# Score banks in pairs for every tile, tile 0's input in halves, and the last down projection in two passes, in an eight-core encoder layer

## What was changed

- All tiles are in `FAST`, and the bonuses of six streams have new values.
- `WRITTEN` names for each chunk the use in which its bfloat16 copy is stored.
- Tile 0's input is loaded in two halves around the first weights; the first two units of gate products wait for the first half alone. The sample's input and the weights of slots 1 to 4 come after POOL's memsets.
- Tile 1's input and tile 0's residual are loaded at the end of tile 0's gate and up products.
- The last down projection runs the prompt's first pair of blocks and the sample first, then the second pair in a pass of its own, with its weights loaded again; norms of that tile go pair by pair, the sample's first.
- In the scheduling model, a few landing times are new, among them that of the sample's starting sums (`sio`).

```diff
-FAST = (ORDER[0], LAST)
+FAST = ORDER
...
-WRITTEN = {"gu1": (1, 2, 3), "dn1": (1, 2, 3), "win": (1, 2, 3), "wout": (1, 2, 3), "wq": (1, 2, 3), "wo": (1, 2, 3), "gu2": (1, 2), "dn2": (1, 2), "wk": (9,), "wv": (9,)}
+WRITTEN = {
+    "gu1": (1, 2, 3, 1, 2, 3, 1, 2, 3, 1, 2, 3, 1, 2, 3, 1, 2, 3, 1, 2, 3, 1),
+    "dn1": (1, 2, 3, 3, 3, 2, 3, 2, 3, 1, 2),
+    "win": (1, 2, 3, 1, 2, 3, 1, 2, 3, 1),
+    "wout": (1, 2, 3, 1),
+    "wq": (1, 1, 1, 3),
+    "wo": (1, 2, 3, 1),
+    "gu2": (1, 2, 1, 2, 2, 2, 1, 2, 1, 2, 1, 2, 1, 2, 1, 2, 1, 2, 1, 2, 1, 2),
+    "dn2": (1, 2, 1, 2, 1, 2, 1, 2, 1, 2, 1),
+    "wk": (9,), "wv": (9,),
+}
...
+PLACED = ((30, ('consts',)), (100, ('setup',)), (219, ('xf', 0)), (219, ('x1',)))
...
-        return [("dn", f, t, i) for i in range(4 * (21 + dn_pairs(f, t)))]
+        return [("dn", f, t, i) for i in range(4 * (21 + dn_pairs(f, t)) if (f, t) != (2, LAST) else 8 * NFC + 4)]
...
-        for t in (before, SMP) if before == LAST else (before,):
-            units += [("lna", 3, t)] + [(v, 3, t, b) for b in range(blocks(t)) for v in ("lng", "lnb")]
+        for t in (SMP, before) if before == LAST else (before,):
+            for pr in range(pairs(t)) if t == LAST else (None,):
+                units += [("lna", 3, t) + (() if pr is None else (pr,))] + [(v, 3, t, b) for b in (range(blocks(t)) if pr is None else (2 * pr, 2 * pr + 1)) for v in ("lng", "lnb")]
...
+def dn_steps(f, t, i):
+
+    if (f, t) == (2, LAST):
+        first = 4 * NFC + 4
+        steps = [(0, i, (t, 0)), (1, i - 4, (SMP, 0))] if i < first else [(0, i - first, (t, 1))]
+    else:
+        steps = [(pr, i - 4 * pr, dn_part(f, t, pr)) for pr in range(dn_pairs(f, t))]
+    last = len(steps) - 1
+    return [(pr, lin, v, vp, pr == last) for pr, lin, (v, vp) in steps if 0 <= lin < 4 * NFC]
...
 BONUS = {
     "mid": (0.2, 0.15, 0, 0.15, 0.1, 0.05, 0.05, 0.6, 0.15),
-    "norm": (0, 0.05, 0.1, 0.15, 0.4, 0.3, 0.2, 0.3, 0),
-    "head": (0.4, 0, 0.15, 0.2, 0.2, 0.4, 0.05, 0.4, 0.1),
-    "gate": (0, 0.3, 0, 0, 0, 0, 0.3, 0, 0.4),
-    "smp": (0.05, 0.3, 0, 0.4, 0, 0.05, 0.15, 0.2, 0.15),
-    "mem": (0.15, 0.1, 0.3, 0.3, 0.05, 0.3, 0.1, 0.05, 0),
+    "norm": (0, 0.1, 0.1, 0, 0.4, 0.3, 0.2, 0.3, 0.4),
+    "head": (0.4, 0.05, 0.15, 0.2, 0.2, 0.4, 0.05, 0, 0),
+    "gate": (0, 0.1, 0.4, 0.1, 0, 0, 0.3, 0, 0.2),
+    "smp": (0.3, 0.3, 0.3, 0.4, 0, 0.3, 0.15, 0.3, 0),
+    "mem": (0.1, 0.15, 0, 0.1, 0.15, 0.3, 0.4, 0.05, 0.1),
 }
...
         elif u[0] == "sp":
-            self.done[("sio", u[1])] = self.at(("sic", u[1])) + 3.0
+            self.done[("sio", u[1])] = self.at(("sic", u[1])) + 9.0
...
-    clock.done[("xT", ORDER[0])] = 16.5
-    clock.done[("xT", SMP)] = 18.0
-    clock.dma = 7.0
+    clock.done[("xT", ORDER[0])] = 13.0
+    clock.done[("xT", SMP)] = 17.0
+    clock.dma = 7.5
...
-                        if f == 1:
+                        if f == 1 and (t, fc, part) == (ORDER[0], 0, "g") and step < 2:
+                            pe.wait_ge("xTa")
+                        elif f == 1:
                             pe.wait_ge("xT", t)
...
-                    if unit == ("gu", 1, 0, 12, "g", 0):
+                    if kind == "x1":
                         load_x(1)
...
+            e.dma_start(out=xb[0][:, 0:4, :], in_=xpT[0][:, 0:4, :]).then_inc(*M.landed("xca", ("xTa",)))
             load_weights(0)
-            load_x(0)
-            load_x(SMP)
-            for i in range(1, NSLOT):
-                load_weights(i)
+            e.dma_start(out=xb[0][:, 4:8, :], in_=xpT[0][:, 4:8, :]).then_inc(*M.landed("xc0", ("xT", 0)))
             e.memset(biasL[:, :], 0.0)
...
             e.memset(vS[:, 0:8, :, 128:129], 1.0).then_inc(*M.inc("sample_p", ("pool_init",)))
+            load_weights(1)
+            load_x(SMP)
+            for i in range(2, NSLOT):
+                load_weights(i)
```

More of the change, by code:

```diff
@@ L169, in dense_units @@
         if p < 0:
-            units[100:100] = [("setup",)]
-            units[30:30] = [("consts",)]
-        units += ([("xf", after)] if after < 2 else []) + dn(1, after)
+            units += dn(1, after)
+            for at, u in sorted(PLACED, reverse=True):
+                units[at:at] = [u]
+        else:
+            units += ([("xf", after)] if after < 2 else []) + dn(1, after)
     return units
@@ L331, in work_of @@
         return Work([("y", u[1] - 2)])
-    if k in ("consts", "setup", "xf"):
+    if k == "setup":
+        return Work([("constants",)], 0.0, [("DVE", 3.0, None)])
+    if k in ("consts", "x1", "xf"):
         return Work()
@@ L362, in work_of @@
             deps.append(("gain", f, t))
[L363 to L366, removed]
+        for pr, lin, v, vp, last in dn_steps(f, t, i):
+            if True:
                 q, fc = lin // NFC, lin % NFC
-                v, vp = dn_part(f, t, pr)
                 if v == SMP:
@@ L375, in work_of @@
                     acquire.append(("dn%d" % f, lin // 8))
-                release += lin % 8 == 7 and pr == last
+                release += lin % 8 == 7 and last
                 if fc == NFC - 1:
@@ L380, in work_of @@
     if k == "lna":
-        _, gi, t = u
+        gi, t = u[1:3]
         last = {0: ("bns", 1, t, pairs(t) - 1), 3: ("bns", 2, t, pairs(t) - 1), 1: ("bns", "wout", t, pairs(t) - 1), 2: ("bns", "wo", t, pairs(t) - 1)}[gi]
-        return Work([last], 0.0, [("DVE", 0.2 * blocks(t) + 0.2, None), ("POOL", POW, ("lnr", gi, t))])
+        if len(u) > 3:
+            last = ("bns", 2, t, u[3])
+        return Work([last], 0.0, [("DVE", 0.2 * blocks(t) + 0.2, None), ("POOL", POW, ("lnr",) + u[1:])])
     if k == "lng":
         _, gi, t, b = u
-        return Work([("lnr", gi, t)] + ([("gainS", gi)] if t == SMP and gi in (1, 2) else []), 0.0, [("DVE", 1.3, u)])
+        return Work([("lnr", gi, t) + ((b // 2,) if (gi, t) == (3, LAST) else ())] + ([("gainS", gi)] if t == SMP and gi in (1, 2) else []), 0.0, [("DVE", 1.3, u)])
     if k == "lnb":
@@ L625, in follow @@
     def follow(self, u, end):
[L627 to L630, removed]
+        if u[0] == "consts":
+            self.done[("constants",)] = self.other(end, 1.5) + 8.0
         elif u[0] == "wk_":
@@ L636, in follow @@
             self.other(end, 0.25)
-        elif u[0] == "gu" and u[1:] == (1, 0, 12, "g", 0):
+        elif u[0] == "x1":
             self.done[("xT", 1)] = max(end + 12.0, self.other(end, 2.0))
@@ L950, in xn_of, with norm_blocks @@
             return xn[f][n % 2], (xn_freed[f][n - 2] if n >= 2 else None)
+        def norm_blocks(unit):
+            return list(range(blocks(unit[2]))) if len(unit) < 4 else [2 * unit[3], 2 * unit[3] + 1]
         def norm_set(gi, t):
@@ L1093, in dense @@
                         _, f, t, u = unit
-                        for pr in range(dn_pairs(f, t)):
-                            if 0 <= u - 4 * pr < 4 * NFC:
-                                down(unit, f, t, u - 4 * pr, pr)
+                        for step in dn_steps(f, t, u):
+                            down(unit, f, t, *step)
                     elif kind == "lnc":
@@ L1116, in gate_up_sample, with down @@
                 op.then_inc(*M.inc(name[0] + "_s", *names))
-            def down(unit, f, t, lin, pr):
+            def down(unit, f, t, pr, lin, v, vp, last):
                 q, fc = lin // NFC, lin % NFC
-                v, vp = dn_part(f, t, pr)
                 h = hT if v < SMP else hS1 if f == 1 else hS2
@@ L1135, in down @@
                     names.append(("dn", f, v, q, vp))
-                if lin % 8 == 7 and pr == dn_pairs(f, t) - 1:
+                if lin % 8 == 7 and last:
                     names.append(done_with(unit, i))
@@ L1660, in norm_stats @@
             def norm_stats(unit, key):
[L1661 to L1665, removed]
+                gi, t = unit[1:3]
+                f, blks = norm_set(gi, t), norm_blocks(unit)
+                dve.wait_ge("bns", f, *key, blks[-1] // 2)
+                for b in blks:
                     op = e.bn_aggr(out=mv[f][:, b, :], in_=st6[f][:, b, :, :].rearrange("p a s -> p (a s)"))
-                op.then_inc(*M.inc("norm_v%d" % f, ("bna", gi, t)))
-                dve.wait_ge("bna", gi, t)
-                e.tensor_scalar(out=rs[f][:, 0:NB], in0=mv[f][:, 0:NB, 1], scalar1=EPS_DN, scalar2=None, op0=ALU.add).then_inc(*M.inc("norm_v%d" % f, ("lnv", gi, t)))
+                op.then_inc(*M.inc("norm_v%d" % f, ("bna", *unit[1:])))
+                dve.wait_ge("bna", *unit[1:])
+                bs = slice(blks[0], blks[-1] + 1)
+                e.tensor_scalar(out=rs[f][:, bs], in0=mv[f][:, bs, 1], scalar1=EPS_DN, scalar2=None, op0=ALU.add).then_inc(*M.inc("norm_v%d" % f, ("lnv", *unit[1:])))
             def norm_of(unit):
@@ L1678, in norm_centre @@
                 f, x, gain = norm_of(unit)
-                dve.wait_ge("lnr", gi, t)
+                dve.wait_ge("lnr", gi, t, *((b // 2,) if (gi, t) == (3, LAST) else ()))
```

(8 more changed lines are left out.)

## The program it belongs to

```python
def trunk_layer(x, k_past, v_past, mem_k, mem_v, layer_idx, p):
    x = post_norm(x, swiglu_half(x, p['ffn1_w_gu'], p['ffn1_w_down']), p['ln1_g'], p['ln1_b'])
    z = x @ p['w_in']
    q, k, v, gu, gv = jnp.split(z, [512, 1024, 1536, 2048], axis=-1)
    ...
    a = diff_attention(q, k_all, v_all, q_start, lam)     # 4 heads x 2 maps, ALiBi, chunk-causal
    ...                                                   # a is normalised for each head
    g_out, v_rows = spatial_gating(gelu(gu), gelu(gv), ...)
    mix = jnp.concatenate([a, g_out], axis=-1) @ p['w_out']
    x = post_norm(x, mix, p['ln2_g'], p['ln2_b'])
    x = post_norm(x, cross_attention(x, mem_k, mem_v, p['cross_wq'], p['cross_wo']), ...)
    x = post_norm(x, swiglu_half(x, p['ffn2_w_gu'], p['ffn2_w_down']), p['ln4_g'], p['ln4_b'])
    return x, k, v, v_rows

def swiglu_half(x, w_gu, w_down):
    gate, up = jnp.split(x @ w_gu, 2, axis=-1)
    return 0.5 * ((silu(gate) * up) @ w_down)
```

## The kernel as it stood

| | before |
|---|---|
| median of 3 executions | 3243.51 us (3238.0 to 3244.09) |
| the profiled execution's own time | 3246.67 us |
| its span, slowest core (core 3) | 3245.1 us |
| spans of all cores | 3208.7 to 3245.1 us |
| PE busy | 3073.8 us (95%) |
| DVE busy | 1661.8 us (51%) |
| ACT busy | 1045.1 us (32%) |
| mean DMA rate of the core | 179 GB/s |

### Profiler output for the unedited kernel

How to read it: one execution, slowest core, us unless ns; L and a number is a source line. 1 busy time by engine, 2 the same in 40 slices (tenths; PEclk the granted TensorE clock), 3 DMA queues, 4 the chain that set the end, 5 groups by cost and what they waited for, 6 DMA issues and landing times.

```text
span 3245.1 us, 62786 instructions; the slowest of 8 cores (3208.7 to 3245.1 us)
## 1 busy us (share of the span) xinstructions
PE 3073.8 (95%) x23380; PEld 1963.2 (60%) x23380; DVE 1661.8 (51%) x3413; ACT 1045.1 (32%) x1584; POOL 255.6 (8%) x411
## 2 busy tenths in 40 slices
PE   7897788999999999999999999999999999989996
PEld 3564565475656656575765766556665657546755
DVE  3244534556444645437447664466644464455653
ACT  1024223422145232552243331542314422563210
POOL 1011101110000000000012011010100000000000
PEclk9999989999999999999999999999999999999998
DMA  9996888899897654447588997777845464525643
GB/s 166 200 184 139 174 202 179 173 198 240 207 224 177 185 184 146 146 122 229 157 203 191 237 225 202 202 167 216 204 153 156 131 214 153 154 70 181 205 144 104
DMA packets 178607, 579.68 MB, mean 179 GB/s; under 512 B 21250, under 2 KB 34692, under 8 KB 172936
## 3 DMA queue, kind: packets, MB, share of 16 engines
q1 hardware_dynamic: 131976, 439.59, 41.8%
q0 software_dynamic: 46336, 136.08, 27.2%
HBM read 624.22 MB, written 87.43 MB: 219 GB/s over the span
## 4 chain that ended last, share of the span: by engine, by line
PE 82%; DMA 12%; DVE 2%; ACT 2%; issue 2%; SPq 1%; POOL 0%; DVEq 0%; POOLq 0%; ACTq 0%
PE psa L1085 22%; PE psa L1130 11%; PE psd L1085 11%; PE pso L1178 5%; PE psd L1130 5%; PE pso L1166 4%; PE pss L1166 4%; PE pso L1321 4%; PE pss L1178 3%; PE pss L1302 2%; PE pso L1085 2%; PE pso L1130 2%; DMA sb_ring<-w_gu 1%; PE pso L1345 1%; DMA scr_gu<-sb_ring 1%
## 5 line engine op out<-in xcount | busy, mean ns | idle before, releaser
L1085 PE MATMUL psa<-sb_xb,sb_ring 128*128 128x512 bf16 x3480 | 841.5, 380 | 17.9 <-DMA sb_xb<-xpT 17.7
L1130 PE MATMUL psa<-sb_ring,sb_hT 128*128 128x256 bf16 x3432 | 531.5, 274 | 10.7 <-DVE sb_r L1652 4.4
L1085 PEld LDWEIGHTS psa<-sb_xb,sb_ring 128*128 128x128 bf16 x3480 | 324.3, 98 | 354.7 <-issue 27.7
L1085 PE MATMUL psd<-sb_xb,sb_ring 128*128 128x512 bf16 x1824 | 456.5, 384 | 8.8 <-DVE sb_sg L1699 4.6
L1130 PEld LDWEIGHTS psa<-sb_ring,sb_hT 128*128 128x128 bf16 x3432 | 332.6, 98 | 53.9 <-issue 12.8
L1130 PE MATMUL psd<-sb_ring,sb_hT 128*128 128x256 bf16 x1628 | 305.9, 273 | 0.0
L1085 PEld LDWEIGHTS psd<-sb_xb,sb_ring 128*128 128x128 bf16 x1824 | 171.5, 99 | 191.6 <-issue 21.6
L1489 ACT ACTIVATE sb_sg<-psa 128x512 f32<-128x512 f32 x217 | 129.4, 597 | 450.4 <-PE psa L1085 447.4
L1699 DVE SCALAR_TENSOR_TENSOR sb_sg<-sb_sg,psa 128x512 f32<-128x512 f32 x217 | 148.8, 686 | 244.7 <-ACT sb_sg L1489 244.4
L1704 DVE TENSOR_TENSOR sb_hT<-psa,sb_sg 128x512 bf16<-128x512 f32 x218 | 150.0, 688 | 124.2 <-PE psa L1085 123.1
L1489 ACT ACTIVATE sb_sg<-psd 128x512 f32<-128x512 f32 x118 | 70.7, 599 | 405.9 <-PE psd L1085 405.9
(11 more groups left out here) (366 smaller groups left out, 3939.5 us busy)
## 6 DMA issues: line engine op xcount, KB each, us to landing
sb_ring<-scr_gu SPq DMA_DIRECT2D x276, 512.0 KB, 4.4
sb_ring<-scr_dn SPq DMA_DIRECT2D x139, 512.0 KB, 4.3
sb_ring<-w_gu POOLq DMA_DIRECT2D x76, 512.0 KB, 8.3
sb_gb<-lng SPq DMA_DIRECT2D x32, 1024.0 KB, 8.1
sb_ring<-scr_win SPq DMA_DIRECT2D x61, 512.0 KB, 5.2
scr_gu<-sb_ring SPq DMA_DIRECT2D x44, 512.0 KB, 6.5
sb_ring<-w_dn POOLq DMA_DIRECT2D x37, 512.0 KB, 8.6
sb_r<-xp SPq DMA_DIRECT2D x32, 512.0 KB, 8.5
```

The costliest lines, as they stand in the source:

```text
L1085: op = e.matmul(acc["gu"][:, 0:T], lhsT=s[:, c:c + 128], rhs=src[:, kc, 0:T], start=kc == 0, stop=kc == KC - 1)
L1130: op = e.matmul(acc[pr][:, b % 2 * 256:b % 2 * 256 + 256], lhsT=h[:, fc, b * 128:(b + 1) * 128], rhs=s[:, lin % 8 * 256:lin % 8 * 256 + 25 ...
```

## Timing with the edit

New time over old: 1.0323, so slower.

| | before | after |
|---|---|---|
| median of the timed executions | 3243.51 us | 3348.58 us |
| ratio to before, 95% interval | 1 | 1.0323 [1.0307, 1.0339] |
| span of the profiled execution, slowest core (core 3 in both) | 3245.1 us | 3347.0 us |
| spans of all cores | 3208.7 to 3245.1 us | 3303.8 to 3347.0 us |

The account below looks back on a forecast made before the run. TensorE was taken to bound the kernel, busy 3073.8 of 3245.1 us. Gains of 10, 11, 2, 3 and 2 us, less 2 given back, sum to 26 us; with possible new waits, 3218 us, range 3201 to 3238 us.

Parts of the forecast that it names:

- score pairs for all eight tiles: Pairs of banks in all tiles: with TensorE busy for all of 2440 to 2640 us, a deeper lag wins little, 2 us.
- The way to the other side: Gate and up projections beside scores, one bank in every tile: sixty waits of 0.69 us cost 42 us, giving 3259 us; slower 0.05.
- The end: After the last down projection: two passes leave two blocks' normalising behind the last sums and move other work ahead, 10 us less.
- loading the weights again: Last down projection's second pass: eleven chunks, 5.8 MB in roughly 19 us, more than queues carry anywhere; 2 us given back.
- The start: First matmul's 17.7 us wait for tile 0's input, and queues 0.92 busy up to 240 us: 2 us and 3 us less.
- the input in halves: Start of tile 0: four matmuls can go with half the input, but the other half lands hardly sooner, 2 us less.
- relieved queues: Up to 240 us: tile 1's later load and new turns of writing weights relieve queues 0.92 busy, 3 us less.
- The middle of tile 0: Sample's starting sums wait 17.8 us for a copy; scheduling it as 9 instead of 3 us lets other work between, 11 us less.

## Review

### Why the prediction was wrong

The change was forecast to save 26 us and ended 105 us over the time before, at 3348.6 us against 3243.5 (ratio 1.0323, interval 1.0307 to 1.0339).

**The main cause** is the part that was valued at 2 us of gain: score pairs for all eight tiles, where before only the first and the last tile put their attention scores in either of two pairs of PSUM banks. With that one line set back to two tiles and everything else of the change kept, the kernel took 3243.1 us (ratio 1.0005, 0.9980 to 1.0031). With that one line changed in the kernel before and nothing else, it took 3351.1 us (ratio 1.0349, 1.0284 to 1.0414).

**The step that failed** was: TensorE is busy for all of a stretch such as 2440 to 2640 us, so a deeper lag of the sums behind the scores has little to win, 2 us. The reading is true, and it bounds the gain only; what such a stretch had to lose was left out of the sum. In the score stage of tile 3, feed-forward work was what filled TensorE while ScalarE took 1.11 us for each exponential of a full step. The new rule gives scores two more banks, and holds gate and up products to one while scores run. In the six middle tiles the score stages (the time in which a tile's scores and sums run) fell from 621 to 384 us, the gate and up products finished in them from 166 to 62, and TensorE's excess in them (their length less the time of the matmuls' columns at full clock) rose from 24 to 87 us. That is 63 of the 119 us that were lost there. The feed-forward work was moved behind the scores. The middle tiles' waits for weights rose from 15.7 to 47.4 us, on core 3. Its queues had moved 46 GB/s in place of 116 in the score stage of tile 3 and 76 in place of 172 in that of tile 4; that this made the weights late was not tried. Tile 4 lost most, 43 us: the sample's attention begins there and is held to the same single bank, and on core 3 TensorE was busy for 41.7 of 60 us at a granted clock of 0.80, where it had been 56.1 of 57 us at 1.00.

The Trainium skill, in "Perfetto Trace Analysis" (Optimizing Tensor Performance), wants independent matmul groups to rotate through different PSUM banks, so that emptying one overlaps with the next group's matmuls. The trace agrees: with one bank, a gate product that ended at 1405.4 us held it until 1407.2 us, and the next one began at 1407.4 us. The Trainium skill's same page (Optimization Strategy) says that where regimes have different limits, "performance may be improved by interleaving those regimes". The runs agree: less of that interleaving, 62 products in the score stages in place of 166, came with 3.2% more time.

**The way to the other side was named, and mis-sized.** The prediction saw the single bank, put it at sixty waits of 0.69 us, ended at 3259 us and gave slower 0.05. TensorE seldom waits for that bank: gate and up products wait 8.7 us for VectorE to empty it in the middle tiles on core 3. The static order places other work first and the products later; the cost shows up elsewhere, as waits for weights and for the read-out of sums (18.9 us, none in the middle tiles before). With three banks allowed in the middle tiles the kernel took 3289.8 us (ratio 1.0133, 1.0056 to 1.0211), so the rule itself is worth about 1.9 of the 3.2 points, 1.1 to 2.7 by that interval. The rest, about 1.3 points, goes with what else the pairs bring: the scores still run ahead, with 108 products in their stages in place of 166, and transposes, gating and cross-attention may take two of the feed-forward banks. Which of these it is stays open. The lag of two steps is little of it: with pairs in two tiles only and the lag in all, the ratio was 1.0047 against 1.0005 without, with overlapping intervals, and a kernel with pairs, three banks and a lag of one was still at 3297 us or more, in two executions, where the kernel before took 3244 on the same chip.

**The end** was forecast at 10 us less, with 2 us given back for loading the weights again. From the last matmul to the end it is 13.1 us in place of 25.9 on core 3, so it gained 2.8 us more than forecast. What VectorE does behind the last matmul fell from 19.4 us to about 9, as expected. The second pass cost nothing that the trace shows: from the first gate product of the last feed-forward to the last matmul it is 144 us in both traces. The forecast held that 5.8 MB in 19 us is more than the queues carry anywhere; they moved 286 GB/s in the second pass, against 282 GB/s between 400 and 420 us in the trace of before. Not all of the 5.8 MB had to come in the pass, as only seven of the eleven chunks were asked for within it.

**The start** was forecast at 2 us for the input in halves, and 3 us for relieved queues. The first matmul comes 5.5 us earlier, but it still waits 11.8 us, for the first weights, and then the second half of the input (1.6 us) and the sample's input (4.2 us) are late: 17.6 us in all on core 3, where the input alone took 17.7. At tile 1's first gate product core 3 is 4.0 us ahead. The DMA share between 120 and 240 us rose from 0.92 to 0.97, with TensorE as busy as before (110.5 us of 120): no relief shows there.

**The middle of tile 0**, where the sample's starting sums wait for a copy through memory, was forecast at 11 us. On core 3, TensorE's idle time at these sums fell from 18.5 to 8.0 us, the size expected; the median of six cores fell only from 19.6 to 15.8. And from tile 0's first scores to tile 1's, the time on core 3 fell only from 297.7 to 294.1 us (median of six cores: 296.8 to 295.6): output projections, memory values and down projections gave back about 10 us, matmuls at the lower clock 7 us, while memory keys gained 6. With score pairs in two tiles alone, in another order, one wait of 14.1 us for the same copy stands again: the model's longer landing time did not remove the dependence.

Together, what was not score pairs was priced at 24 us. With the old bonuses and pairs in two tiles, the ratio was 0.9966 (0.9928 to 1.0004), which would be 11 us; the interval holds 1, so even this gain is not shown. In the traces, the cores are 11.5 us ahead at the first scores of tile 1 and another 12 at the end, and about 9 us are lost between, under a new order that no part was meant to touch.

### What to carry to other kernels

A stretch where the bounding engine has no idle time still has something at stake in a change: ask what fills it, and whether the change lets the filler in. More buffers for one stream are fewer for another. Here a static scheduler that takes the unit that can start first spent them on running ahead with scores: the shorter stage looks like progress, while the filler runs later. Before pricing such a limit by the waits that it makes, count the filler's units in the stage.

### What the runs showed of the hardware

The second pass of the last down projection runs through eleven weight chunks in 19.65 us. TensorE was busy for 19.38 us of it while the queues moved 286 GB/s at a busy share of 0.78, with writes of the output among it. The forecast had put a loss of 2 us on that.

The lower of TensorE's two clock levels (1.2 of 2.4 GHz) had a part in the loss: the stretch from 1640 to 1840 us, granted 1.00 before, was granted 0.94 after, with TensorE 181.6 us busy of 200 in place of 195.6. Within units, matmuls at half speed added about 15 us on core 3 (27.4 to 42.8 us) and about 11 us as the median of six cores. How much of this would go without the waits was not tried by itself.
